# Weight splits for the first two units of a norm in places of their own, a third projection unit in other PSUM banks, and the last square of a norm summed on TensorE

### What does this kernel compute?

```python
def _rmsnorm(x, g):
    xf = x.astype(jnp.float32)
    xf = xf * lax.rsqrt(jnp.mean(xf * xf, axis=-1, keepdims=True) + EPS)
    return (xf * g.astype(jnp.float32)).astype(x.dtype)

def _swiglu(h, wg, wu, wd):
    return (jax.nn.silu(h @ wg) * (h @ wu)) @ wd

def _trunk(x, states, params):
    ...
    for l in range(DEPTH):
        h = _rmsnorm(x, g_mix[l])
        y, st = _mix(h, ...)              # z = h @ w_in, four mixers, y @ w_out
        x = x + y
        h = _rmsnorm(x, g_ffn[l])
        j = l // 2
        if l % 2 == 0:
            x = x + _swiglu(h, ffn_w_gate[j], ffn_w_up[j], ffn_w_down[j])
        else:
            x = x + _moe(h, ...)
    return _rmsnorm(x, g_final), new_states
```

### What was edited?

The extra place for the third unit goes; instead units 0 and 1 after the norms 0, 1 and 2 have two places of their own, in memory that lies idle then, and the units after them use the alternating places. Norm 0 keeps its eight squares apart, VectorE adds them in pairs and TensorE sums the four pairs; units 0, 1 and 2 are split there ahead of the norm's factor. Norms 1 and 2 leave the eighth square out of VectorE's sum: TensorE adds it by a second pair of matmuls. The splits of the first three units are moved ahead: in norm 1 two of them to the last unit of the output projection and the third to the middle of its second part; in norm 2 both remaining ones ahead of the last down addition. The third z unit writes slot 3 rather than slot 0 and waits for no evacuation.

```diff
-        THIRD = [None, (sb("third_hi", ...), sb("third_lo", ...))]
...
+        FIRST = [(sb(f"first_hi{i}", [P, KT * P], F32R, first), sb(f"first_lo{i}", [P, KT * P], F32R, first)) for i in range(2)]
...
-        THIRD_OF = {UB[0] + 2: 0, UB[0] + ZU + OW + 2: 1, UB[1] + 2: 0}
+        FIRST_OF = {b + i: i for b in (UB[0], UB[0] + ZU + OW, UB[1]) for i in range(2)}
...
+        def sums_before(n):
+            return KT // 2 + (n - 1) * (KT - 2) if n else 0
+        def z_slot(p):
+            return slot(3 if p == 2 else p % 2)
# TensorE
             def z(l, p):
...
-                if p >= 2:
+                if p > 2:
                     W(pe, "z_evac", l, p - 1)
...
-                inc(unit(g, slot(p % 2), KT, Hhi, Hlo), "unit_done")
+                inc(unit(g, z_slot(p), KT, Hhi, Hlo), "unit_done")
             def ssq(n):
-                pe.wait_ge(sem["ssum_v"], (n + 1) * (KT - 1))
+                if n == 0:
+                    for j in range(KT // 2):
+                        pe.wait_ge(sem["ssum_v"], j + 1)
+                        for h in range(2):
+                            last = mm(PS[:, 4 + h, 0:HALF], ones, square(0, 2 * j)[:, h * HALF:(h + 1) * HALF],
+                                      j == 0, j == KT // 2 - 1)
+                    inc(last, "ssq_p")
+                    return
+                pe.wait_ge(sem["ssum_v"], sums_before(n) + KT - 2)
                 for h in range(2):
-                    bank = h if n == 2 * LAYERS else 4 + h
-                    last = mm(PS[:, bank, 0:HALF], ones, square_sum(n)[:, h * HALF:(h + 1) * HALF])
+                    mm(PS[:, 4 + h, 0:HALF], ones, square_sum(n)[:, h * HALF:(h + 1) * HALF], True, False)
+                pe.wait_ge(sem["sq_a"], n * KT + KT)
+                for h in range(2):
+                    last = mm(PS[:, 4 + h, 0:HALF], ones, square(n, KT - 1)[:, h * HALF:(h + 1) * HALF], False, True)
                 inc(last, "ssq_p")
# ScalarE
             def split_at(g):
...
-                if g >= SPLIT and g not in THIRD_OF:
+                if g - SPLIT in FIRST_OF:
+                    if g >= 2 * SPLIT:
+                        act.wait_ge(sem["unit_done"], g - 2 * SPLIT + 1)
+                elif g >= SPLIT and g not in FIRST_OF:
                     act.wait_ge(sem["unit_done"], g - SPLIT + 1)
             def z(l, p):
...
-                split_at(UB[l] + p + 2)
+                else:
+                    split_at(UB[l] + p + 2)
             def rn(l, n):
...
+                if n == 0:
+                    for g in range(3):
+                        split_at(g)
                 act.wait_ge(sem["ssq_p"], n + 1)
...
-                if n == 0:
-                    split_at(0)
-                    split_at(1)
             def o(l, m):
                 split_at(UB[l] + ZU + m + 2)
+                if l == 0 and m == OU - 1:
+                    split_at(ZU + OW)
+                    split_at(ZU + OW + 1)
             def o2(l, m):
-                if m % OQ == OQ - 1:
+                if l and m % OQ == OQ - 1:
                     split_at(UB[l] + ZU + OU + m // OQ + 2)
+                elif m == OQ - 1:
+                    split_at(ZU + OW + 2)
# VectorE (its z, o2 and rn as on ScalarE)
             def o(l, m):
                 split_at(UB[l] + ZU + m + 2)
+                if l == 0 and m == OU - 1:
+                    split_at(ZU + OW)
                 dve.wait_ge(sem["unit_done"], UB[l] + ZU + m + 1)
                 tt(halves(X[:, m, :]), slot(m % 2), halves(X[:, m, :]), ALU.add, "wo_add")
+                if l == 0 and m == OU - 1:
+                    split_at(ZU + OW + 1)
             def sq(n, k):
...
-                if k:
+                if n == 0 and k % 2:
+                    dve.wait_ge(sem["sq_a"], k + 1)
+                    tt(square(0, k - 1), square(0, k - 1), square(0, k), ALU.add, "ssum_v")
+                elif n and 0 < k < KT - (n < 3):
# VectorE, dense group
                     for m in range(KT):
+                        if last and m == KT - 1:
+                            split_next(2 * GF + m)
+                            split_at(UB[1] + 2)
                         dve.wait_ge(sem["unit_done"], e * EU + (base + 2 * GF + m + 1))
                         tt(halves(X[:, m, :]), slot(DOWN_SLOT[m]), halves(X[:, m, :]), ALU.add, "down_v")
                         if last and m:
                             sq(2, m - 1)
-                        split_next(2 * GF + m)
+                        if not last or m < KT - 1:
+                            split_next(2 * GF + m)
```

More of the change, by code:

```diff
@@ L160, in build @@
         AF = sb("act_f", [P, 2, TOK], stack=ffn)
-        THIRD = [None, (sb("third_hi", [P, KT * P], F32R, ffn), sb("third_lo", [P, KT * P], F32R, ffn))]
         ffn.close()
[L163 to L166, removed]
+        first = ExitStack()
+        sb("first_pad", [P, 16 * TOK + 6 * CW + 2 * TOK + 3584], stack=first)
+        FIRST = [(sb(f"first_hi{i}", [P, KT * P], F32R, first), sb(f"first_lo{i}", [P, KT * P], F32R, first)) for i in range(2)]
+        first.close()
         experts = ExitStack()
@@ L329, in build, with square @@
         SQ4 = [cut(R0 + o, TOK) for o in (0, TOK, 5 * TOK, 6 * TOK)]
-        def square(k):
-            return SQ4[k % 4]
+        SQ8 = [cut(R0 + TOK * k, TOK) for k in range(KT)]
+        def square(n, k):
+            return SQ4[k % 4] if n else SQ8[k]
+        def sums_before(n):
+            return KT // 2 + (n - 1) * (KT - 2) if n else 0
         def square_sum(n):
@@ L368, in build @@
         LAST = sum(UNITS)
-        THIRD_OF = {UB[0] + 2: 0, UB[0] + ZU + OW + 2: 1, UB[1] + 2: 0}
+        FIRST_OF = {b + i: i for b in (UB[0], UB[0] + ZU + OW, UB[1]) for i in range(2)}
         def split_place(g, k):
-            if g in THIRD_OF:
-                hi, lo = THIRD[THIRD_OF[g]]
+            if g in FIRST_OF:
+                hi, lo = FIRST[FIRST_OF[g]]
                 return hi[:, 0:k * P], lo[:, 0:k * P]
@@ L523, in _ @@
                     pool.wait_ge(sem["unit_done"], UB[0] + ZU + OW + 3)
-                    inc(pool.memset(S[:, 1024:4608], 0.0), "beat_g")
+                    inc(pool.memset(S[:, 1024:3584], 0.0), "beat_g")
                     own(pool, "beat_g")
@@ L747, in ssq_tokens @@
             def ssq_tokens():
-                pe.wait_ge(sem["ssum_v"], 4 * (KT - 1))
+                pe.wait_ge(sem["ssum_v"], sums_before(2 * LAYERS - 1) + KT - 1)
                 for i in range(NT):
@@ L1210, in z @@
                     table("sigmoid_and_others")
-                split_at(UB[l] + p + 2)
+                else:
+                    split_at(UB[l] + p + 2)
                 act.wait_ge(sem["unit_done"], UB[l] + p + 1)
-                ps = slot(p % 2)
+                ps = z_slot(p)
                 if u == 0:
@@ L1258, in sq @@
                     act.wait_ge(sem["down_v"], KT * (DENSE - 1) + k + 1)
-                if k >= 4:
-                    act.wait_ge(sem["ssum_v"], n * (KT - 1) + max(k - 4, 1))
-                ex(square(k), X[:, k, :], ACT.Square, "sq_a")
+                if n and k >= 4:
+                    act.wait_ge(sem["ssum_v"], sums_before(n) + max(k - 4, 1))
+                ex(square(n, k), X[:, k, :], ACT.Square, "sq_a")
             def rn(l, n):
@@ L1591, in group @@
                     for f in range(GF):
-                        split_next(2 * f)
+                        if e or f:
+                            split_next(2 * f)
                         act.wait_ge(sem["unit_done"], e * EU + (base + 2 * f + 1))
@@ L1702, in z @@
             def z(l, p):
-                split_at(UB[l] + p + 2)
+                if p:
+                    split_at(UB[l] + p + 2)
             def o(l, m):
                 split_at(UB[l] + ZU + m + 2)
+                if l == 0 and m == OU - 1:
+                    split_at(ZU + OW)
                 dve.wait_ge(sem["unit_done"], UB[l] + ZU + m + 1)
                 tt(halves(X[:, m, :]), slot(m % 2), halves(X[:, m, :]), ALU.add, "wo_add")
+                if l == 0 and m == OU - 1:
+                    split_at(ZU + OW + 1)
             def o2(l, m):
@@ L1733, in sq @@
                 total = square_sum(n)
-                if k:
+                if n == 0 and k % 2:
+                    dve.wait_ge(sem["sq_a"], k + 1)
+                    tt(square(0, k - 1), square(0, k - 1), square(0, k), ALU.add, "ssum_v")
+                elif n and 0 < k < KT - (n < 3):
                     dve.wait_ge(sem["sq_a"], n * KT + k + 1)
                     if k > 1:
-                        dve.wait_ge(sem["ssum_v"], n * (KT - 1) + k - 1)
-                    tt(total, square(0) if k == 1 else total, square(k), ALU.add, "ssum_v")
+                        dve.wait_ge(sem["ssum_v"], sums_before(n) + k - 1)
+                    tt(total, square(n, 0) if k == 1 else total, square(n, k), ALU.add, "ssum_v")
             def rn(l, n):
```

### What did one profiled run look like?

One profiled execution on the slowest core, in us unless ns is written; L12 is line 12 of the kernel. 1 busy time (PEld: TensorE's weight loads), 2 busy tenths in 40 slices (PEclk: granted clock), 3 DMA queues, 4 the chain that ended last, 5 costly groups with the idle time before them and its releaser, 6 DMA issues.

```text
span 2033.7 us, 35347 instructions
## 1 busy us (share of the span) xinstructions
PE 1857.6 (91%) x14277; PEld 1772.5 (87%) x14277; DVE 1181.6 (58%) x1755; ACT 835.3 (41%) x1276; POOL 186.5 (9%) x226
## 2 busy tenths in 40 slices
PE   5999989897999999989999988969999999999983
PEld 5988887797999999979988878959999999999973
DVE  4765444565333233366744347558788788888773
ACT  5532233434221223246222235235556556556552
POOL 2022200100100000010321001000000000000021
PEclk9999998898999999989999989979999999999995
DMA  5311021122952233222111211238778678778673
GB/s 159 89 42 43 22 75 57 37 66 64 412 200 92 84 91 105 84 66 78 43 32 36 70 57 46 68 117 255 224 248 276 215 247 273 216 247 272 217 220 88
DMA packets 74993, 271.20 MB, mean 133 GB/s; under 512 B 13728, under 2 KB 16176, under 8 KB 72832
## 3 DMA queue, kind: packets, MB, share of 16 engines
q1 hardware_dynamic: 63328, 219.77, 34.1%
q0 software_dynamic: 11552, 49.81, 7.4%
HBM read 234.22 MB, written 35.32 MB: 133 GB/s over the span
## 4 chain that ended last, share of the span: by engine, by line
PE 77%; DVE 11%; ACT 4%; issue 3%; DMA 2%; POOL 1%; DVEq 0%; POOLq 0%; SPq 0%; ACTq 0%
PE ps L647 76%; DVE sb_w_lo L2330 4%; DVE sb_s L1686 2%; DVE sb_afg L2366 1%; ACT sb_s L1205 1%; ACT sb_w_hi L1196 1%; DMA sb_w_raw<-in_wd 1%; DVE sb_s L1694 1%; PE ps L1135 1%; DVE sb_w_lo L1683 1%; POOL sb_y L505 1%; DVE sb_h_lo L1686 0%; ACT sb_ga L1205 0%; DVE sb_gb L1686 0%; PE ps L1125 0%
## 5 line engine op out<-in xcount | busy, mean ns | idle before, releaser
L647 PE MATMUL ps<-sb_h_hi,sb_w_hi 128*128 128x260 f32 x1904 | 557.6, 293 | 25.8 <-DVE sb_h_lo L1686 17.4
L647 PE MATMUL ps<-sb_h_hi,sb_w_lo 128*128 128x260 f32 x1904 | 547.8, 288 | 0.0
L647 PE MATMUL ps<-sb_h_lo,sb_w_hi 128*128 128x260 f32 x1904 | 547.2, 287 | 0.0
L647 PEld LDWEIGHTS ps<-sb_h_hi,sb_w_hi 128*128 128x128 f32 x1904 | 369.6, 194 | 36.9 <-issue 20.8
L647 PE MATMUL ps<-sb_hg,sb_w_hi 128*128 128x320 f32 x1408 | 379.0, 353 | 15.1 <-DVE sb_w_lo L2330 8.3
L1196 ACT ACTIVATE sb_w_hi<-sb_w_raw 128x1024 fp32r<-128x1024 f32 (+2 forms) x141 | 150.6, 1070 | 558.7 <-PE ps L647 558.4
L1619 ACT ACTIVATE sb_w_hi<-sb_w_raw 128x1024 fp32r<-128x1024 f32 (+1 forms) x241 | 276.1, 1146 | 251.7 <-PE ps L647 236.3
L647 PEld LDWEIGHTS ps<-sb_h_lo,sb_w_hi 128*128 128x128 f32 x1904 | 369.4, 194 | 1.2 <-issue 1.0
L647 PEld LDWEIGHTS ps<-sb_h_hi,sb_w_lo 128*128 128x128 f32 x1904 | 369.0, 194 | 0.0
L1683 DVE TENSOR_TENSOR sb_w_lo<-sb_w_raw,sb_w_hi 128x1024 fp32r<-128x1024 f32 (+2 forms) x141 | 177.9, 1262 | 322.9 <-ACT sb_w_hi L1196 322.8
L647 PE MATMUL ps<-sb_hg,sb_w_lo 128*128 128x160 f32 x1408 | 332.0, 236 | 0.0
(11 more groups left out here) (279 smaller groups left out, 2395.4 us busy)
## 6 DMA issues: line engine op xcount, KB each, us to landing
sb_w_raw<-in_wgu SPq DMA_DIRECT2D x223, 512.0 KB, 4.1
sb_w_raw<-in_wd SPq DMA_DIRECT2D x80, 704.0 KB, 6.5
sb_w_raw<-in_wz SPq DMA_DIRECT2D x62, 512.0 KB, 3.5
rows_y<-sb_s POOLq DMA_DIRECT2D x16, 1280.0 KB, 33.3
sb_w_raw<-in_wo SPq DMA_DIRECT2D x16, 384.0 KB, 3.1
rows_y<-sb_x POOLq DMA_DIRECT2D x16, 320.0 KB, 5.6
sb_x<-in_xT SPq DMA_DIRECT2D x8, 260.0 KB, 5.5
rows_h<-sb_rows POOLq DMA_DIRECT2D x5, 416.0 KB, 4.9
```

The lines of the kernel that those rows point to most:

```text
L647: return pe.matmul(out, lhsT, rhs, start=start, stop=stop, skip_group_check=True)
```

### What were the times without the change?

| what | value |
|---|---|
| median of 3 runs | 2034.6 us |
| the profiled execution, its span | 2035.46 us, 2033.7 us |
| TensorE matmuls busy | 1857.6 us (91% of the span) |
| VectorE, ScalarE busy | 1181.6 us (58%), 835.3 us (41%) |
| the chain that ended last, TensorE / VectorE / ScalarE | 77% / 11% / 4% |
| norm 0: matmul of the sums, first unit's first matmul | 14.85 us, 22.82 us |
| norm 1: last output product ends about, matmul of the sums, first unit's first matmul | 475.3 us, 479.35 us, 484.95 us |
| norm 2: last down product, matmul of the sums, first unit's first matmul | 866.95 us, 870.14 us, 875.02 us |

### What did the forecast say?

TensorE was taken to set the time nearly everywhere, through idle time around norms 0, 1, 2 and the slow clock behind it. 7.4 + 2 + 0.9 - 0.5 = 9.8 us, less 2.3, gives 7.5 us: 2027.0 us, 2023.0 to 2032.0.

### Did it help?

About level: a run takes 0.4% less time than it did.

The changed kernel takes 2028.47 us, the median of 8 runs (2025.0 to 2032.55); the kernel before took 2037.13 us in the 8 runs that stand beside it (2034.34 to 2038.75). The ratio is 0.996 with a 95% interval of 0.9949 to 0.997, which is 6.1 to 10.4 us off 2037.13. The profiled execution spans 2024.2 us where that of before spans 2033.7.

What follows compares the result with a forecast made beforehand.

Steps and rivals of the forecast that it cites:

- The third projection unit: Third z unit, both layers: removing TensorE's wait for unit 0's evacuation gains 3.7 us per layer, about a third returned later.
- the new wait ahead of the fourth unit: Projection, each layer: about 0.6 us is lost until unit 3 is split.
- What was to be given back: Later in the projection: about 2.3 us returns, as ScalarE's and VectorE's gate rows still start from the same evacuation.
- The slow clock: Behind the third z unit's standstill: granted clock 0.50 for about 3.3 us; removing it gains about 1.6 us per layer.
- The start: Norm 0: two low parts, 2.36 us on VectorE, move ahead of the factor; 2 us of gain.
- The splits did not wait for loads: Norm 0: ScalarE's three splits may wait for loads; in the slower case the third costs 1 us more.
- the sum in pairs on TensorE: Norm 0: four pairs on a slow TensorE gain little over the chain of additions.
- Norm 2: At norm 2: a low part (1.2 us) and an addition (0.7 us) leave, two matmuls enter; 0.9 us of gain.
- Norm 1: At norm 1: about 1.1 us net gained in the tail, 2.35 us lost among VectorE's additions; about 0.5 us of loss.

### Why was the prediction right?

The main cause of the 0.4% (0.3 to 0.51, that is 6.1 to 10.4 us) is that TensorE no longer stands still at two kinds of places: at the start, where its first projection matmul comes 3.28 us earlier (19.53 us where it was 22.82, before rounding), and ahead of the third projection unit of each layer, where 2.68 and 2.67 us of standstill are gone. Alone, the start brought 0.18% (0.01 to 0.35) and the third unit's slot 0.31% (0.18 to 0.43). The third unit's waits by themselves come to 2.4 us, less than the 3.7 to 8.8 us that its slot brought alone; the slow clock behind the standstills fits the rest, but how much of it the clock is over all runs is not shown. The forecast was 2027.0 us in 2023.0 to 2032.0 and faster; 2028.47 us was measured. Its total was right, some of its terms were not, and that their errors nearly cancel is luck.

- **The third projection unit, forecast 3.7 us in each layer and a third of it back later.** The standstill, 2.7 us, and the new wait ahead of the fourth unit, 0.6 us, came as forecast: 2.67 to 2.68 us went, 0.67 us came. What was to be given back came two units later as a wait of 0.8 us in layer 0 and 0.77 us in layer 1, for a low part that stands behind the gate rows in VectorE's list; 1.6 us in all instead of 2.3. The page PSUM — Partial Sum Buffer of the Trainium skill, under "Engine vs sequencer instructions", calls VectorE's queue strictly first in, first out; the trace agrees, for the high part of this unit was ready 4.0 us before its low part started. Without the clock this leaves 1.2 us a layer.
- **The slow clock, forecast as 1.6 us behind each such standstill.** This step was mis-sized, as a thing that always comes. In the kernel before the granted clock fell to 1.2 GHz behind both standstills, and with the start changed alone behind both again; with the third unit alone put back into the changed kernel the same 2.67 us were there twice and the clock stayed at 2.4 GHz. It cost 1.7 us where it fell (7 us at a mean clock of 0.76), so four of six is a mean of 1.1 us each, an estimate from three traces. The page TensorE: Matmul & The Clock Gate of the Trainium skill says in its Part 1 that how many matmuls run slow at a kernel's start varies from run to run of one kernel. Three traces of the same start agree: the projection's first matmuls began 0.22 us apart, not 0.12, until 25.6 us in the kernel before, until 26.6 us with the third unit's slot alone changed and until 28.2 us with the start alone put back.
- **The start, forecast 2 us.** The mechanism was right and the size too small: 3.28 us. The two low parts left the path as said: from the end of the sums to the first matmul it took 4.17 us instead of 5.89, 1.72 us less. The splits did not wait for loads, as ScalarE made its three high parts back to back from 12.68 to 15.61 us. The term that was mis-sized is the sum in pairs on TensorE, which was to gain little: the sums ended at 15.36 us where they had ended at 16.92, 1.56 us earlier, since VectorE's last addition ended at 13.5 us instead of 14.7 and TensorE had begun on the earlier pairs at 9.95.
- **Norm 2, forecast 0.9 us.** 0.86 us was measured, 7.17 us from the last product to the first matmul against 8.03. The forecast put the low part and the addition on one side and the two matmuls on the other; with the sum given back to VectorE it took 7.10 us, so the low part moved ahead is all of it and the sum on TensorE none.
- **Norm 1, forecast a loss of 0.5 us from splits in front of VectorE's additions.** The loss was 0.3 us between the two traces, 24.45 us against 24.15 from the low part ahead of the last output unit's addition to the first matmul behind the norm. With the splits put back it took 22.36 us, 2.1 us less, which looks like the forecast cost of 2.35 us. But 0.95 us of it is a fall of the clock in the changed kernel: with only the last square given back to VectorE the same splits stood in the same places, the clock did not fall there, and they cost 1.14 us, about half of the forecast. In that kernel the tail from the last addition to the first matmul took 8.0 us instead of 6.3, 0.96 us of it slow clock, so the sum on TensorE gained about 0.7 us. The lead over the kernel before even grew by 0.55 us up to the dense block, as the first matmuls behind the norm ran at 1.2 GHz for 3.1 us where it had been 4.9.

With the terms as measured (3.28 us for the start, 2.4 for the third units' waits, 2.2 for their clock at its mean, 0.86 for norm 2, 0.3 lost at norm 1) the sum is about 8.4 us, an estimate; 8.1 us was measured, 0.4% of 2037.13, and 7.5 us was forecast. More came from the start than forecast and less from the third unit's clock.

### What carries over to other kernels?

A result that waits for its evacuation can go to banks that lie idle, but look at the units behind it: the wait returns in part where a later unit's preparation stands behind other work in an engine's list. Move a preparation ahead only into idle time of its engine: two weight splits of 1.2 us in front of a chain of additions that sets the pace cost 1.14 us, and 0.95 us more where the clock fell behind the longer wait; a split behind that chain, in VectorE's idle time, held nothing up. A term that is clock and not wait is worth its mean over several executions, not what one profile shows, and a difference between two traces is a wait only once the clock of both has been compared.

### What was not expected of the hardware?

Executions of the same code differ by the granted clock by as much as single parts of this change bring. Behind ten standstills of TensorE of 2.67 to 2.78 us (six ahead of a third projection unit, four ahead of the last output unit's addition) the clock fell to 1.2 GHz six times and stayed at 2.4 GHz four times. It shows in longer stretches too: the same part of the first projection, from low part 16 to low part 30, in the changed kernel and in the one with only the third z unit put back (windows: length, busy times, mean clock):

```profile
127.41:343.10 215.69, 200.38 (x1549) 185.66 (x1550) 106.64 (x147) 57.58 (x104) 40.20 (x37) 0.97 0.15 47
```

```profile
128.46:348.40 219.94, 204.34 (x1556) 189.18 (x1555) 107.94 (x147) 57.56 (x104) 43.13 (x38) 0.95 0.15 46
```

The code is the same and so is TensorE's idle time, 15.3 and 15.6 us; the stretch is 4.25 us longer at a mean clock of 0.95 instead of 0.97. What makes the clock fall in one execution and not in the other was not found. The 8 runs of the changed kernel lie 7.55 us apart, so parts of 1 or 2 us were read from waits in the traces and not from times.
